# Output halves of an encoder block finished by their last two contraction pairs together, with four split weight tiles resident and the final gain applied ahead of the scale in the last rows

### What does this kernel compute?

```
h = rms_norm(x, norm_g)
q, k, v, z_a, u_b, z_b, g_a, g_b = split(h @ w_in)
y_a = (windowed_gqa(q, k, v, sink) * silu(z_a)) @ w_branch_a
y_b = (multiscale_pool(u_b, pool_w, pool_scale) * silu(z_b)) @ w_branch_b
merged = sigmoid(g_a) * y_a + sigmoid(g_b) * y_b
x = x + merged @ w_out
return rms_norm(x, final_norm_g)      # x * rsqrt(mean(x*x) + eps) * gain, per token
```

### What does the change do?

Three things are changed.

- The split weights get 4 slots (`SPLITS` = 4), while the splits are still asked for 3 tiles ahead (`AHEAD` = 3). The memory for the fourth slot comes from the space set aside for DMA descriptors, which is set to 1024 bytes per partition in place of the default.
- TensorE takes only output tiles 0 to 3 for all row blocks. Then, block by block and half by half, it adds pairs 2 and 3 together (tiles 4 + half and 6 + half), so that `out_done` comes after 12 matmuls.
- VectorE normalises both halves of a block behind the first residual add of the next block, block 0 included (L695 and L477 are gone). In the last block the gain is multiplied in first (`apply_gain`, into `closing`, a part of the tile `u` that is free by then), while the row's factor is still being found. Half 0 is then scaled by ScalarE, which also issues its store, and half 1 by VectorE, whose store SyncE issues.

```diff
-SPLITS = 3
+SPLITS = 4
+AHEAD = 3
...
+        closing = u_flat[:, 0:D]
...
-            for m in range(1, NB):
+            for m in range(NB - 1):
                 for half in range(2):
                     cols = slice(half * T, (half + 1) * T)
-                    sp.wait_ge(y_norm, 2 * m + half)
+                    sp.wait_ge(y_norm, 2 * m + half + 1)
                     sp.dma_start(out[m * P:(m + 1) * P, cols], y[:, m, cols]).then_inc(stored, 16)
+            sp.wait_ge(y_norm, 2 * NB - 1)
+            sp.dma_start(out[(NB - 1) * P:NB * P, T:D], closing[:, T:D]).then_inc(stored, 16)
...
-                    split(INDEX[t] + SPLITS)
+                    split(INDEX[t] + AHEAD)
...
+            act.wait_ge(y_gained, 1)
+            act.wait_ge(y_rstd_done, NB)
+            nc.scalar.activation(closing[:, 0:T], closing[:, 0:T], ACT.Copy,
+                                 scale=y_rstd[:, NB - 1:NB]).then_inc(y_scaled, 1)
+            act.wait_ge(y_scaled, 1)
+            act.dma_start(out[(NB - 1) * P:NB * P, 0:T], closing[:, 0:T]).then_inc(stored, 16)
...
+            def apply_gain(half):
+                cols = slice(half * T, (half + 1) * T)
+                dve.wait_ge(y_done, 2 * (NB - 1) + half + 1)
+                nc.vector.tensor_tensor(closing[:, cols], y[:, NB - 1, cols], g_final[:, cols],
+                                        ALU.mult).then_inc(y_gained, 1)
...
             for m in range(NB):
                 add_residual(m, 0)
-                if m > 2:
-                    normalise_y(m - 2, 1)
+                if m:
+                    for half in range(2):
+                        normalise_y(m - 1, half)
+                if m == NB - 1:
+                    apply_gain(0)
                 add_residual(m, 1)
-                if m:
-                    normalise_y(m - 1, 0)
+                if m == NB - 1:
+                    apply_gain(1)
                 output_ms(m)
-            normalise_y(NB - 2, 1)
-            for half in range(2):
-                normalise_y(NB - 1, half)
+            dve.wait_ge(y_rstd_done, NB)
+            dve.wait_ge(y_gained, 2)
+            nc.vector.tensor_scalar(closing[:, T:D], closing[:, T:D], y_rstd[:, NB - 1:NB], None,
+                                    ALU.mult).then_inc(y_norm, 1)
...
-            for i in range(6):
+            for i in range(4):
...
-            pe.wait_ge(split_lo, split_count(NW - 1))
             pe.wait_ge(merged_l, KD)
             for m in range(NB):
                 for half in range(2):
+                    if m == 0:
+                        pe.wait_ge(split_lo, split_count(INDEX[("out", 4 + half)]))
+                    output(m, 4 + half)
+                    if m == 0:
+                        pe.wait_ge(split_lo, split_count(INDEX[("out", 6 + half)]))
                     output(m, 6 + half).then_inc(out_done, 1)
...
-    nc = bacc.Bacc("TRN2", target_bir_lowering=False, num_devices=1)
+    nc = bacc.Bacc("TRN2", target_bir_lowering=False, num_devices=1, dynamic_dma_scratch_size=1024)
```

More of the change, by code:

```diff
@@ L256, in build @@
         y_scaled = sem("y_scaled")
-        y_norm_end = sem("y_norm_end")
+        y_gained = sem("y_gained")
         stored = sem("stored")
@@ L473, in _ @@
                                         ALU.pow).then_inc(y_rstd_done, 1)
[L474 to L478, removed]
         @block.scalar
@@ L647, in finish @@
                 for t in tiles:
-                    split(INDEX[t] + SPLITS)
+                    split(INDEX[t] + AHEAD)
             sum_hi()
-            split(INDEX[("k", 0)] + SPLITS)
-            split(INDEX[("v", 0)] + SPLITS)
+            split(INDEX[("k", 0)] + AHEAD)
+            split(INDEX[("v", 0)] + AHEAD)
             keep_rstd()
             for j in range(4):
-                split(INDEX[("q", j)] + SPLITS)
+                split(INDEX[("q", j)] + AHEAD)
                 if j == 0:
@@ L680, in _ @@
                 finish([t])
-            for i in range(len(OUT_TILES) - SPLITS):
-                split(INDEX[("out", i)] + SPLITS)
+            for i in range(len(OUT_TILES) - AHEAD):
+                split(INDEX[("out", i)] + AHEAD)
             for m in range(NB):
@@ L977, in _ @@
                 if j < 3:
-                    split(INDEX[("za", j)] + SPLITS)
+                    split(INDEX[("za", j)] + AHEAD)
                     silu(("za", j))
@@ L993, in _ @@
                     silu(HEAD_TILES[-1])
-                    split(INDEX[HEAD_TILES[-1]] + SPLITS)
+                    split(INDEX[HEAD_TILES[-1]] + AHEAD)
                     read_dense(tiles[-1])
```

### Where does the old version spend its time?

The page is one execution under the profiler, slowest core; times in us unless marked ns, Lnnn a source line. Parts: engine busy times, 40 slices in busy tenths (PEclk is TensorE's granted clock), DMA queues, the critical chain, the costliest instruction groups (busy, mean ns, idle before and its releaser), DMA issues.

```text
span 359.1 us, 4195 instructions; the slowest of 8 cores (356.9 to 359.1 us)
## 1 busy us (share of the span) xinstructions
PE 345.2 (96%) x1596; PEld 275.2 (77%) x1596; DVE 217.9 (61%) x347; ACT 153.6 (43%) x272; POOL 65.2 (18%) x58
## 2 busy tenths in 40 slices
PE   5999999999999999999999999999999999999992
PEld 3877787878787787778878888888888888888881
DVE  1698699666677987879765453544445354422166
ACT  3693526434565766667461331313323313212142
POOL 1070980000202606426350000000000000000031
PEclk9899999999999999999999999999999999999997
DMA  7973313321001120121338444132231313240015
GB/s 180 270 209 106 117 61 118 117 68 58 7 2 58 58 68 1 60 66 59 119 66 254 157 142 142 61 118 75 103 117 58 117 60 117 82 137 17 0 44 191
DMA packets 12213, 34.67 MB, mean 97 GB/s; under 512 B 2336, under 2 KB 2848, under 8 KB 12192
## 3 DMA queue, kind: packets, MB, share of 16 engines
q1 hardware_dynamic: 12048, 34.39, 30.2%
q10 hardware_dynamic: 144, 0.00, 0.0%
HBM read 32.29 MB, written 2.10 MB: 96 GB/s over the span
## 4 chain that ended last, share of the span: by engine, by line
PE 78%; DVE 11%; DMA 3%; ACT 3%; issue 3%; SPq 1%; POOL 1%; POOLq 0%; DVEq 0%
PE bank L1033 23%; PE bank L1034 22%; PE bank L1035 22%; PE bank L1142 3%; PE bank L1129 3%; DMA arena_f<-in_x_t 3%; DVE w_lo L706 2%; DVE h_lo L712 2%; PE bank L1127 2%; PE bank L1154 2%; PE bank L1155 2%; DVE arena_r L810 1%; DVE u L741 1%; ACT h_hi L495 1%; POOL x_rstd L373 1%
## 5 line engine op out<-in xcount | busy, mean ns | idle before, releaser
L1033 PE MATMUL bank<-h_hi,w_hi 128*128 128x512 f32 (+1 forms) x288 | 109.5, 380 | 1.2 <-DVE w_lo L706 1.2
L1034 PE MATMUL bank<-h_lo,w_hi 128*128 128x512 f32 (+1 forms) x288 | 106.8, 371 | 0.0
L1035 PE MATMUL bank<-h_hi,w_lo 128*128 128x512 f32 (+1 forms) x288 | 106.7, 370 | 0.0
L706 DVE TENSOR_TENSOR w_lo<-raw,w_hi 128x1024 fp32r<-128x1024 f32 (+1 forms) x52 | 63.4, 1226 | 52.6 <-ACT w_hi L490 52.6
L1033 PEld LDWEIGHTS bank<-h_hi,w_hi 128*128 128x128 f32 x288 | 54.2, 188 | 14.2 <-issue 3.1
L1035 PEld LDWEIGHTS bank<-h_hi,w_lo 128*128 128x128 f32 x288 | 54.2, 188 | 9.8
L1034 PEld LDWEIGHTS bank<-h_lo,w_hi 128*128 128x128 f32 x288 | 54.3, 189 | 9.3
L490 ACT ACTIVATE w_hi<-raw 128x1024 fp32r<-128x1024 f32 (+1 forms) x52 | 50.9, 989 | 20.1 <-PE bank L1035 20.1
L472 POOL TENSOR_TENSOR y_rstd<-y_ms,minus_half 128x1 f32<-128x1 f32 x4 | 2.7, 663 | 162.3 <-DVE y_ms L942 162.2
L578 ACT ACTIVATE arena_f<-arena_f 128x512 f32<-128x512 f32 x16 | 10.1, 632 | 45.5 <-DVE arena_f L804 45.5
L804 DVE TENSOR_TENSOR arena_f<-bank,rstd_row 128x512 f32<-128x512 f32 x26 | 17.8, 685 | 18.5 <-PE bank L1035 18.5
(11 more groups left out here) (142 smaller groups left out, 525.5 us busy)
## 6 DMA issues: line engine op xcount, KB each, us to landing
raw<-in_w_in SPq DMA_DIRECT2D x32, 512.0 KB, 3.4
raw<-in_w_ab SPq DMA_DIRECT2D x8, 512.0 KB, 3.6
raw<-in_w_out SPq DMA_DIRECT2D x8, 512.0 KB, 3.3
arena_f<-in_x_t SPq DMA_DIRECT2D x8, 384.0 KB, 11.2
arena_f<-in_x SPq DMA_DIRECT2D x4, 512.0 KB, 4.9
out<-arena_f SPq DMA_DIRECT2D x8, 256.0 KB, 2.2
raw<-in_w_in SPq DMA_DIRECT2D x4, 256.0 KB, 6.8
g_final<-in_final_g SPq DMA_DIRECT2D x1, 512.0 KB, 16.5
```

The costliest lines, as they stand in the source:

```text
L706: nc.vector.tensor_tensor(w_lo[:, w % SPLITS, 0:n], raw[:, w % RAWS, 0:n], w_hi[:, w % SPLITS, 0:n].bitcast(F32), ALU.subtract).then_inc(s ...
L1033: nc.tensor.matmul(dst, a[0], b[0], start=start, stop=False)
L1034: nc.tensor.matmul(dst, a[0], b[1], start=False, stop=False)
L1035: return nc.tensor.matmul(dst, a[1], b[0], start=False, stop=stop)
```

### How fast was the old version?

| | |
|---|---|
| timed, three executions | 360.95, 361.58 and 361.30 us; median 361.3 |
| profiled execution, span of the slowest core (core 4) | 359.1 us (all cores: 356.9 to 359.1) |
| median of the timed executions less that span | 2.2 us |
| TensorE busy (matmul) | 345.2 us, 96% |
| VectorE busy | 217.9 us, 61% |
| ScalarE busy | 153.6 us, 43% |
| GpSimd busy | 65.2 us, 18% |
| mean granted TensorE clock of core 4 | 0.988 |

### Faster or slower?

Run time stayed within half a per cent, down by 0.28%.

The changed kernel takes 360.08 us (median of five, 359.42 to 360.49), the kernel before 360.95 us in the same comparison (360.88 to 361.58). The ratio is 0.9972 with a 95% interval of 0.9960 to 0.9983: 0.28% faster, 1.0 us. The forecast was 360.3 us, range 359.7 to 361.1. It took 1.0 us off 361.3, the median of the first three executions of the kernel before; the two medians of the comparison differ by 0.87 us. Executions in which the cores of a die showed a lower granted clock (0.81 to 0.96 in place of 0.98 to 1.00) took 13 us or more longer, whatever the kernel, and are left out of all times and ratios here.

What follows compares the result with a forecast made beforehand. TensorE, without gaps in the output stage, was taken as the bound, leaving the 7.17 us behind its last matmul. 0.30 queue, 0.44 power and about 0.3 shorter multiply took 1.0 off 361.3: 360.3 us, range 359.7 to 361.1.

Steps and rivals of the forecast that it cites:

- TensorE can't end sooner: Output stage: TensorE busy 44.50 of 44.50 us, so the change can only shorten what follows its last matmul.
- Slots worth nothing: Split weights: ScalarE's five waits for a slot end 5.57 us sooner, worth 0 because TensorE wasn't waiting for these splits.
- Matmul interval unchanged at 0.232 us: Output stage: 192 matmuls before and after, with the same operands, at 0.232 us each.
- VectorE's timetable: Last rows: VectorE's instructions placed by start-to-start distances, with the last add at 351.97, 0.30 us sooner.
- Power 0.55: Last rows: GpSimd's last power takes 0.55 us in place of 0.99 with VectorE idle, 0.44 us sooner.
- ScalarE's issue at 355.02: Last rows: ScalarE's scaling copy takes 0.71 us, then it issues its own store at about 355.02.
- Payloads share the engines: Last two stores: same DMA engines, so gain 1.0 us; the rival that they overlap, gain 1.45, had chance 0.08.
- Payload 1.38 us long: Last two stores: 0.524 MB at about 378 GB/s take 1.38 us together, last byte at 357.0.
- 1.1 us from the last byte to the end: End of the kernel: 1.1 us from the stores' last byte to the end of the span, giving 358.1.
- Slow queue: Rival at the last stores: ScalarE's queue is slow, its store lands at 358.7, 361.3 us, no change; chance 0.13.
- descriptor memory: Rival in the first 20 us: 1024 bytes for descriptors slow large transfers, 8% rate loss costing 1.7 us; chance 0.04.
- late tile 7: Rival in the output stage's first row block: TensorE waits for tile 7, 3.3 us late giving 362.0; chance 0.03.

Runs made afterwards that it cites:

- slots and pairs: Kernel before with four split-weight slots, smaller descriptor memory and TensorE's new order, but the old tail; ratio 0.9990 to the kernel before.
- whole multiplies: Changed kernel without the gain taken ahead: last block normalised by two VectorE multiplies behind the power, both stores from SyncE; ratio 0.9980 to the kernel before.
- both scales on VectorE: Changed kernel with the gain still ahead, but both last scales on VectorE and both stores from SyncE; ratio 0.9978 to the kernel before.
- the tail without the pairs: Changed kernel with TensorE's old order, a half every 1.39 us; ratio 1.0065 to the kernel before.
- gain late: Changed kernel with the second gain multiply behind the mean in place of ahead of it; ratio 0.9981 to the kernel before.
- both stores by SyncE: Changed kernel with both last stores issued by SyncE, ScalarE still scaling its half; ratio 0.9966 to the kernel before.
- half of one store left out: Changed kernel that does not write 256 of the 1024 columns of the output's last block (SyncE's store); ratio 0.9957 to the kernel before.
- the control: Changed kernel run once more, unaltered, beside the follow-up kernels; ratio 0.9976 to the kernel before.
- slots alone: Kernel before with only the four split-weight slots and the 1024-byte descriptor memory; ratio 1.0003 to the kernel before.

### Why the prediction came out

Counted by the last byte (medians of 8 cores, read to some 0.05 us), the gain of 0.97 us, 6.49 to 5.52, is made of four parts that the experiments set side by side: 0.27 from the new order of TensorE (slots and pairs, 6.22); 0.44 from both normalises having moved ahead of the last add, which lets the power run alone (whole multiplies, 5.78); 0.26 from the gain taken ahead (the change, 5.52); 0 from the second engine (both scales on VectorE, 5.52). The prediction had 0.30, 0.44 and about 0.3. The shares stand in this order of steps only: the tail without the pairs shows that they don't add up in another. The 0.26 and the 0 rest on the last byte alone, since the ratios can't tell these kernels apart.

- *TensorE can't end sooner*: held. No gap before or after, cover of tile 7 1.6 us as worked out.
- *Slots worth nothing*: held (1.0003). A detail missed: I wrote that five waits would move forward by 5.57 us. There are four, of 14.7 us together, because tile 3's split found its slot free.
- *Matmul interval unchanged at 0.232 us*: missed on this core. (351.19 - 306.62)/191 = 0.2334, against 0.2324. Over 192 matmuls that is 0.19 us. The change isn't needed for it: 3 of the 8 cores of the kernel before have 0.2333 or 0.2334, and 4 of 8 after.
- *VectorE's timetable*: held to 0.07 us on every instruction counted from the last matmul, the 0.48 of the scale included.
- *Power 0.55*: held, and shown by gain late to hang on the multiply beside it.
- *ScalarE's issue at 355.02*, 3.49 us after the last matmul's start: it came at 3.55, since its scale started 0.06 us behind VectorE's and not with it. (The slack of that queue, given as 0.43, is 0.45 by its own two moments, 355.86 and 356.31; nothing hung on it.)
- *Payloads share the engines*: held. Three kernels show it: both stores by SyncE, half of one store left out, both scales on VectorE. The Trainium skill (DMA: Bandwidth & Descriptors, "Issuing engines are not separate DMA queues") says that DMAs started by different engines run on the same 16 DMA engines; the median last byte of 5.52 us, whichever engine issued the second store, agrees.
- *Payload 1.38 us long*: mis-sized on core 4, where it took 1.54. Predicted last byte 5.47, measured 5.51 or 5.52 on six cores, 5.61 on core 2 and 5.63 on core 4. The rate is not bounded by 384 GB/s either: windows of 0.4 us read up to 405.
- *1.1 us from the last byte to the end*: mis-sized as a constant. It was core 4's value, the largest. Over the cores it goes from 0.81 to 1.11 before, and from 0.89 to 1.31 after, up to 1.60 in the control. This is why the median tail fell by 0.74 us while the last byte came 0.97 sooner; core 4, on which the sum was made, had 0.98 and fell by 0.96. That the tail of core 4 came out at 6.21 where the sum has 6.17 is thus in part luck: a payload that ended 0.16 us late and 0.12 us less behind it cancel.
- *Slow queue, descriptor memory, late tile 7*: none came. ScalarE's store landed 2.7 us after its issue, with the payload of both in front of it. The first 20 us of core 4 moved 241 GB/s at a share of 0.82 of the DMA engines, before 236 at 0.87, and slots alone has the old time. TensorE has no gap.

Two things stay open. The first is why the last part of the payload ran slower on some cores. The packet records show only how: on core 4 after the change, 36 of the last 256 packets took over 120 ns and up to 225, where no packet of the last two stores took over 108 ns before, on any core. Such packets occur on two cores of the changed kernel, on three of the control, and on two each of slots alone and of slots and pairs, so the new tail isn't needed for them. The second is the time from the last byte to the end. Its last 0.40 us, from the landing of the last store to the end of the span, are the same before and after on every core; what varies lies between the last packet and that landing. Its median over the cores was 0.89 before, 1.05 and 1.07 in the two profiled executions of the change, 1.00 in slots alone and 0.91 with both scales on VectorE. Whether the change itself gives back some 0.1 us there is not settled by one execution of each.

### What carries over to other kernels?

When the matrix engine has no gaps, value a change of the end from the last matmul to the last byte, and place each instruction by start-to-start distances: here that gave the issue times to 0.06 us. Two stores that followed each other within their payload's time behaved as one payload here; bring the first one forward, and don't spend an engine or a queue on the second, nor cut the rows short to do it. A tail that puts more work between two hand-overs pays only if the hand-overs are moved apart with it: here the kernel with the new tail was 1.0 us faster than before with them and 2.3 us slower without.

### What was not expected of the hardware?

- TensorE's interval for 512 columns in the output stage is one of two values, 0.2324 or 0.2334 us, and which of the two a core has changes from run to run, with the granted clock at 1.00 in both (windows above).
- A packet of 1 KB occupied its DMA engine for 48 ns and one of 2 KB for 86 to 87, so that shorter rows cost rate: 323 to 343 GB/s in place of 384 to 405 in the windows of core 0, the engines' share being 0.98 to 1.06 in both.
- A power of 128x1 on GpSimd took 0.55 us alone and 0.93 to 0.99 behind a VectorE multiply of two SBUF tensors that had started 0.16 us before it.
